# Final RMSNorm and output store moved into the last weight group of the second feed-forward phase (encoder layer, 8 cores)

## Chip, cores and metric

One Trainium2 chip, 8 cores, all running the same program on their own share of the data. The metric is the device time in microseconds of the slowest core.

## The reference, cut to what matters

One encoder layer runs over two groups of requests: first half-step feed-forward (FFN1), a mixer (convolution group and recurrent group), cross attention over memory tokens, second half-step feed-forward (FFN2), and then a final RMSNorm whose result is the output.

```
def rms_norm(x, g):
    y = x * lax.rsqrt(jnp.mean(x * x, axis=-1, keepdims=True) + EPS)
    return y * g

def swiglu(x, w_gate, w_up, w_down):
    return (jax.nn.silu(x @ w_gate) * (x @ w_up)) @ w_down

    ...
    x = x + 0.5 * swiglu(rms_norm(x, w['ffn2_norm']), w_gate, w_up, w_down)   # (1024 -> 2816 -> 1024)
y_prompt = rms_norm(xp, final_norm)
y_sample = rms_norm(xs, final_norm)
```

Each core has 2112 tokens (one prompt stream of 2048 frames and two sample streams of 32), each of 1024 float32 features.

## The kernel before

**Data.** The residual `xres` stays in on-chip memory for the whole kernel, as 17 tiles of 128 tokens by 1024 features in float32 (the last tile has 64 real rows). A small scheduler class records for every operation which keys it reads and writes and turns that into semaphore waits. Each engine executes its own list strictly in the order in which the program text issued it; nothing is reordered later. For DMAs issued by SyncE (SP) the same holds: one list, in order. `S.barrier()` makes every engine wait for everything issued so far.

**FFN2** is the function `ffn_phase` (called for FFN1 too). The 22 blocks of 128 hidden features are split into six weight groups, five of four blocks and a last one of two. The 2112 tokens are split into five token groups, four of 512 tokens (four tiles) and one of 128 (one tile, t=16). The 30 items are (weight group, token group) pairs, weight group outermost, so items 25 to 29 are the last weight group. The loop issues `GU(i+1)` and then `DOWN(i)`:

- `GU(i)`: for each block of the group, 8 matmuls into the bank `pg` (L367), 8 into `pu` (L371), a Silu on ScalarE (ACT, L374) and a multiply on VectorE (DVE, L376) that writes `hT`. `hT` has one buffer for even and one for odd items; `pg` and `pu` have two banks each.
- `DOWN(i)`: for each token tile of the item and each half of the 1024 features, one matmul per block of the group into `pd` (L394; four in most groups, two in the last), then one DVE operation that adds 0.5 times `pd` into `xres` (L398). `pd` has two banks, so TensorE can be two halves ahead of DVE. An item of four tiles has eight such halves.

In DVE's list the two multiplies of `GU(i+1)` therefore stand ahead of the eight adds of `DOWN(i)`, and those ahead of the multiplies of `GU(i+2)`. After the last item comes a barrier.

**The final phase** is `final_phase`: it loads the final gain into `gb` (128 partitions by 1024), runs `norm_stats` over all 17 tiles (per tile one Square with accumulation on ACT, L298; per four tiles one Ln, L300, and one Exp, L302), then per tile one DVE operation that multiplies by the reciprocal root and the gain into one of two buffers `yb` (L1060), and a store of 512 KB issued by SP. With two buffers, the operation of tile t waits until the store of tile t-2 has landed.

Of the kernel before, what the change touches and what calls it, by code (L numbers as in the profile page):

```python
# [7 lines left out]
F32 = mybir.dt.float32  # L8
BF16 = mybir.dt.bfloat16
AF = mybir.ActivationFunctionType  # L10
ALU = mybir.AluOpType
AX = mybir.AxisListType

D = 1024
# [6 lines left out]
NT = 17  # L21
# [3 lines left out]
EPS = 1e-6  # L25
# [184 lines left out]
def build_nc(stop_after=None):  # L210
    nc = bass.Bass("TRN2", target_bir_lowering=False)

    def din(name, shape):
        return nc.dram_tensor(name, list(shape), F32, kind="ExternalInput").ap()

    def dout(name, shape):
        return nc.dram_tensor(name, list(shape), F32, kind="ExternalOutput").ap()
# [8 lines left out]
    w2g = din("w2g", [D, FF]); w2u = din("w2u", [D, FF]); w2d = din("w2d", [FF, D])  # L226
# [11 lines left out]
    y_out = dout("y_out", [T, D])  # L238
# [7 lines left out]
    with ExitStack() as st:  # L246
        S = Sched(nc, st)

        def sb(ctx, name, shape, dt):
            return ctx.enter_context(nc.sbuf_tensor("sb_" + name, list(shape), dt))  # L250
# [4 lines left out]
        def A(fn, r, w, **k):  # L255
            return S.op("act", fn, reads=r, writes=w, **k)

        def V(fn, r, w, **k):
            return S.op("dve", fn, reads=r, writes=w, **k)
# [4 lines left out]
        def P(fn, r, w, signal=True):  # L264
            return S.op("pe", fn, reads=r, writes=w, signal=signal)

        xres = sb(st, "xres", [128, NT, D], F32)
# [6 lines left out]
        sqj = sb(st, "sqj", [128, D], BF16)  # L274
# [13 lines left out]
        tile_rows = lambda t: 64 if t == 16 else 128  # L288

        def load_gain(g_dram):  # L290
            S.dma("sp", gb[:], g_dram.partition_broadcast(128), "ld_gb", writes=["gb"])

        def norm_stats():
            for t0 in range(0, NT, 4):
                t1 = min(NT, t0 + 4)
                ck = t0 // 4
                for t in range(t0, t1):
                    A(lambda e, t=t: e.activation(out=sqj[:], in_=xres[:, t, :], func=AF.Square, accum_out=ss[:, t:t + 1]),  # L298
                      [("x", t), ("xpad",)], ["sqj", ("ss", t)])
                A(lambda e, t0=t0, t1=t1: e.activation(out=lnt[:, t0:t1], in_=ss[:, t0:t1], func=AF.Ln, bias=EPS, scale=1.0 / D),  # L300
                  [("ss", t) for t in range(t0, t1)], [("lnt", ck)])
                A(lambda e, t0=t0, t1=t1: e.activation(out=rstd[:, t0:t1], in_=lnt[:, t0:t1], func=AF.Exp, scale=-0.5), [("lnt", ck)], [("rstd", ck)])  # L302

        def norm_tile_T(t, pT, pTkey, dst_ap, dst_keys, par):
            V(lambda e: e.scalar_tensor_tensor(out=xnb[par][:], in0=xres[:, t, :], scalar=rstd[:, t:t + 1], in1=gb[:],  # L305
                                               op0=ALU.mult, op1=ALU.mult),
              [("x", t), ("xpad",), ("rstd", t // 4), "gb"], ["xnb"])
            for k in range(KC):
                P(lambda e, k=k: e.transpose(out=pT[:, k * 128:(k + 1) * 128], in_=xnb[par][:, k * 128:(k + 1) * 128], identity=idb[:]),  # L309
                  ["xnb", "idb"], [pTkey], signal=(k == KC - 1))  # L310
            A(lambda e: e.copy(out=dst_ap, in_=pT[:, 0:1024].rearrange("p (k t) -> p k t", k=KC)), [pTkey], dst_keys)  # L311

        def ffn_phase(tag, g_dram, wg_d, wu_d, wd_d):
            GF = 4
            groups = []
            f0 = 0
# [5 lines left out]
            tgs = [(0, 512), (512, 512), (1024, 512), (1536, 512), (2048, 128)]  # L322
            with ExitStack() as ph:
# [15 lines left out]
                def load_group(gi, after=()):  # L339
                    f0, gf = groups[gi]  # L340
                    s = gi % NS
                    S.dma("pool", wgs[s][:, :, 0:gf * 128], wg_v[:, :, f0 * 128:(f0 + gf) * 128], f"ldwg{s}", writes=[("wg", tag, s)], reads=list(after))
                    S.dma("pool", wus[s][:, :, 0:gf * 128], wu_v[:, :, f0 * 128:(f0 + gf) * 128], f"ldwu{s}", writes=[("wu", tag, s)])
                    S.dma("pool", wds[s][:, 0:gf, :], wd_v[:, f0:f0 + gf, :], f"ldwd{s}", writes=[("wd", tag, s)])
# [4 lines left out]
                norm_stats()  # L349
                for t in range(NT):  # L350
                    norm_tile_T(t, pT[t % 2], ("pT", tag, t % 2), xnT[:, :, t * 128:(t + 1) * 128], [("xnT", tag, t)], t % 2)

                items = [(gi, ti) for gi in range(len(groups)) for ti in range(len(tgs))]

# [26 lines left out]
                def DOWN(i):  # L381
                    gi, ti = items[i]
                    f0, gf = groups[gi]
                    s = gi % NS
                    c0, n = tgs[ti]
                    tiles = list(range(c0 // 128, (c0 + n) // 128))
                    par = i % 2
                    for t in tiles:
                        lc = t * 128 - c0
                        for dh in range(2):  # L390
                            b = dcount[0] % 2
                            dcount[0] += 1
                            for fi in range(gf):
                                P(lambda e, fi=fi, b=b, lc=lc, dh=dh: e.matmul(pd[b][:, :], lhsT=hT[par][:, fi, lc:lc + 128],  # L394
                                                                              rhs=wds[s][:, fi, dh * 512:(dh + 1) * 512],
                                                                              start=(fi == 0), stop=(fi == gf - 1)),
                                  [("hT", tag, par, fi), ("wd", tag, s)], [("pd", tag, b)], signal=(fi == gf - 1))
                            V(lambda e, b=b, t=t, dh=dh: e.scalar_tensor_tensor(out=xres[:, t, dh * 512:(dh + 1) * 512], in0=pd[b][:, :], scalar=0.5,  # L398
                                                                               in1=xres[:, t, dh * 512:(dh + 1) * 512], op0=ALU.mult, op1=ALU.add),
                              [("pd", tag, b), ("x", t)], [("x", t)])  # L400
                    if ti == len(tgs) - 1 and gi + NS < len(groups):
                        load_group(gi + NS)

                GU(0)
                for i in range(len(items)):
                    if i + 1 < len(items):
                        GU(i + 1)
                    DOWN(i)
                S.barrier()

        def conv_phase(ymc):
# [354 lines left out]
        def mixer_phase():  # L766
            with ExitStack() as mph:
                ymc = sb(mph, "ymc", [128, 4, TP], BF16)
                conv_phase(ymc)
                hgrn_phase(ymc)  # L770
# [271 lines left out]
        if os.environ.get("MK_SKIP_FFN1") != "1":  # L1042
            ffn_phase("f1", n_ffn1, w1g, w1u, w1d)
        if stop_after != "ffn1":
            if os.environ.get("MK_SKIP_MIX") != "1":
                mixer_phase()
            if stop_after != "mix":
                attn_phase()
                if stop_after != "attn":
                    ffn_phase("f2", n_ffn2, w2g, w2u, w2d)  # L1050

        def final_phase():
            with ExitStack() as ph:
                yb = [sb(ph, f"yb{i}", [128, D], F32) for i in range(2)]
                load_gain(n_final)
                norm_stats()
                for t in range(NT):
                    par = t % 2
                    rows = tile_rows(t)
                    V(lambda e, t=t, par=par: e.scalar_tensor_tensor(out=yb[par][:], in0=xres[:, t, :], scalar=rstd[:, t:t + 1], in1=gb[:],  # L1060
                                                                    op0=ALU.mult, op1=ALU.mult),
                      [("x", t), ("xpad",), ("rstd", t // 4), "gb"], [("yb", par)])
                    S.dma("sp", y_out[t * 128:t * 128 + rows, :], yb[par][0:rows, :], f"st_y{par}", reads=[("yb", par)])

        def dump_x():
            for t in range(NT):
                rows = tile_rows(t)
                S.dma("sp", y_out[t * 128:t * 128 + rows, :], xres[0:rows, t, :], "st_dbg", reads=[("x", t)])

        if stop_after in ("ffn1", "mix", "attn", "ffn2"):  # L1070
            dump_x()
        else:
            final_phase()
        S.build()
    return nc

# [68 lines left out]
```

How the kernel before makes its waits and increments, by code:

```python
            def f(e):  # L192
                for ent in prog[name]:
                    if ent[0] == "wait":
                        e.wait_ge(ent[1], ent[2])
                    else:
                        ins = ent[1](e)
                        if ent[2] is not None:
                            ins.then_inc(ent[2], ent[3])
```

## Time and profile before

| what | us |
|---|---|
| median of 2 timed runs | 2497.12 (2495.15 to 2499.09) |
| the profiled execution's own time | 2497.23 |
| span of its slowest core (core 7), first to last instruction | 2495.7 |
| spans of the eight cores | 2483.6 to 2495.7 |

The span leaves 1.53 us of the execution's own time outside. In the rows PE is TensorE's matmuls, PEld its weight loads, DVE VectorE, ACT ScalarE, SPq the DMAs issued by SyncE. Times are in us from the start of the span.

### The profile page before, as it was taken

Reading aid. Unit: us, or ns where it says so; the run is one execution under the profiler, and the core shown is the slowest. Engines: PE = TensorE matmul, PEld = TensorE weight load, DVE = VectorE, ACT = ScalarE, POOL = GpSimd, SP = SyncE. Lnnn points to the kernel's source line nnn. Section 1 sums busy time; section 2 is a strip of 40 time slices with the busy share of each in tenths; the row PEclk is TensorE's granted clock in tenths of the full one; section 3 lists DMA queues with packets and bytes.
Section 4 is the critical chain, followed back from the end, with each engine's and each line's share of the span. In section 5 each row is a group of like instructions: output and inputs, shape, how many; then the busy total and the mean of one; then the engine's idle time right before and its main releaser. Section 6 shows DMA issues by size and latency. Waiting matters only on the chain.

```text
span 2495.7 us, 26387 instructions; the slowest of 8 cores (2483.6 to 2495.7 us)
## 1 busy us (share of the span) xinstructions
PE 1814.3 (73%) x9354; PEld 836.2 (34%) x9354; DVE 859.3 (34%) x1199; ACT 697.3 (28%) x1242; POOL 55.8 (2%) x80
## 2 busy tenths in 40 slices
PE   0699999996677771565746534477763999999991
PEld 0344444442333340232322212233332444444440
DVE  1343343446321211334343420133333334343345
ACT  4201111112332234424344243233435111111103
POOL 0000000000000000000000000000000000000000
PEclk9999999999788885787868666688875999999996
DMA  9212312201100008000000019200007031131003
GB/s 210 40 15 37 51 24 28 26 1 19 26 1 0 1 4 126 0 1 1 1 1 0 5 39 162 44 1 1 1 1 110 1 51 27 25 51 18 9 1 148
DMA packets 53617, 81.43 MB, mean 33 GB/s; under 512 B 3035, under 2 KB 34523, under 8 KB 53489
## 3 DMA queue, kind: packets, MB, share of 16 engines
q0 software_dynamic: 42288, 53.48, 15.0%
q1 hardware_dynamic: 11201, 26.26, 3.3%
q8 instruction: 78, 1.28, 0.2%
q14 instruction: 50, 0.41, 0.1%
HBM read 121.49 MB, written 11.72 MB: 53 GB/s over the span
## 4 chain that ended last, share of the span: by engine, by line
PE 65%; ACT 13%; DVE 10%; issue 6%; DMA 3%; SPq 1%; another core or an unknown queue 1%; ACTq 0%; DVEq 0%; POOL 0%; POOLq 0%
PE ps_pd_f L394 13%; PE ps_pg_f L367 13%; PE ps_pu_f L371 13%; PE ps_c_pc L503 5%; ACT sb_sqj L298 3%; PE ps_hb L738 3%; DVE sb_xnb L305 3%; PE ps_a_pA L1029 2%; PE ps_a_pA L895 2%; PE ps_hb L633 1%; PE ps_pT_f L309 1%; PE ps_c_pp L476 1%; DVE sb_xres L398 1%; DMA sb_gb<-n_ffn 1%; ACT L655 1%
## 5 line engine op out<-in xcount | busy, mean ns | idle before, releaser
L394 PE MATMUL ps_pd_f<-sb_wd_f,sb_hT_f 128*128 128x512 bf16 x1496 | 372.0, 378 | 21.4 <-DVE sb_xres L398 13.9
L374 ACT ACTIVATE sb_sg_f<-ps_pg_f 128x512 f32<-128x512 f32 (+1 forms) x220 | 117.3, 533 | 892.5 <-PE ps_pg_f L367 873.4
L367 PE MATMUL ps_pg_f<-sb_xnT_f,sb_wg_f 128*128 128x512 bf16 (+1 forms) x1760 | 362.5, 349 | 0.0
L371 PE MATMUL ps_pu_f<-sb_xnT_f,sb_wu_f 128*128 128x512 bf16 (+1 forms) x1760 | 359.7, 347 | 0.0
L398 DVE SCALAR_TENSOR_TENSOR sb_xres<-ps_pd_f,sb_xres 128x512 f32<-128x512 f32 x408 | 281.1, 692 | 111.9 <-PE ps_pd_f L394 109.3
L376 DVE TENSOR_TENSOR sb_hT_f<-sb_sg_f,ps_pu_f 128x512 bf16<-128x512 f32 (+1 forms) x220 | 133.7, 608 | 512.4 <-PE ps_pu_f L371 483.4
L367 PEld LDWEIGHTS ps_pg_f<-sb_xnT_f,sb_wg_f 128*128 128x128 bf16 x1760 | 160.5, 98 | 170.4 <-issue 3.3
L371 PEld LDWEIGHTS ps_pu_f<-sb_xnT_f,sb_wu_f 128*128 128x128 bf16 x1760 | 159.4, 98 | 166.7 <-issue 1.2
L394 PEld LDWEIGHTS ps_pd_f<-sb_wd_f,sb_hT_f 128*128 128x128 bf16 x1496 | 125.4, 96 | 255.2 <-issue 149.2
L305 DVE SCALAR_TENSOR_TENSOR sb_xnb<-sb_xres,sb_rstd,sb_gb 128x1024 bf16<-128x1024 f32 x85 | 109.0, 1282 | 247.7 <-PE ps_c_pT L309 60.8
L309 PE MATMUL ps_pT_f<-sb_idb,sb_xnb 128*128 128x128 bf16 x272 | 34.4, 306 | 123.7 <-DVE sb_xnb L305 110.5
L503 PE MATMUL ps_c_pc<-sb_ubf,sb_dg 128*128 128x512 bf16 (+1 forms) x620 | 117.2, 351 | 9.5 <-DVE sb_ubf L483 5.6
L298 ACT ACTIVATE sb_sqj<-sb_xres 128x1024 bf16<-128x1024 f32 x102 | 107.4, 1053 | 55.8 <-DMA sb_xres<-x_in 13.9
L738 PE MATMUL ps_hb<-sb_wout,sb_ymc 128*128 128x512 bf16 (+1 forms) x136 | 62.0, 510 | 56.3 <-DVE sb_ymh L733 56.3
L895 PE MATMUL ps_a_pA<-sb_a_xg,sb_wq 128*128 128x512 bf16 (+1 forms) x320 | 88.9, 376 | 6.4 <-ACT sb_a_xg L311 6.4
L645 PE MATMUL ps_hb<-sb_h_xg,sb_win 128*128 128x512 bf16 (+1 forms) x480 | 87.4, 344 | 5.1 <-ACT sb_sgate L651 5.1
L503 PEld LDWEIGHTS ps_c_pc<-sb_ubf,sb_dg 128*128 128x128 bf16 x620 | 55.0, 102 | 67.3 <-issue 11.4
L677 PE MATMUL ps_hb<-sb_idb,sb_kd 128*128 128x128 bf16 (+1 forms) x68 | 10.6, 264 | 82.5 <-DVE sb_kd L664 82.5
L309 PEld LDWEIGHTS ps_pT_f<-sb_idb,sb_xnb 128*128 128x128 bf16 x272 | 26.3, 137 | 131.7 <-issue 131.7
L309 PE MATMUL ps_hb<-sb_idb,sb_xnb 128*128 128x128 bf16 x136 | 30.7, 271 | 49.4 <-DVE sb_xnb L305 33.2
L1029 PE MATMUL ps_a_pA<-sb_wo,sb_oT 128*128 128x512 bf16 (+1 forms) x272 | 61.3, 387 | 4.1 <-ACT sb_oT L1019 4.1
L645 PEld LDWEIGHTS ps_hb<-sb_h_xg,sb_win 128*128 128x128 bf16 x480 | 41.1, 99 | 51.0 <-issue 5.7
(189 smaller groups left out, 1670.8 us busy)
## 6 DMA issues: line engine op xcount, KB each, us to landing
sb_xres<-x_in SPq DMA_DIRECT2D x4, 2048.0 KB, 26.8
y_out<-sb_yb SPq DMA_DIRECT2D x16, 512.0 KB, 2.7
sb_wg_f<-w1g POOLq DMA_DIRECT2D x5, 1024.0 KB, 12.5
sb_wu_f<-w1u POOLq DMA_DIRECT2D x5, 1024.0 KB, 17.9
sb_wd_f<-w1d POOLq DMA_DIRECT2D x5, 1024.0 KB, 10.1
sb_wg_f<-w2g POOLq DMA_DIRECT2D x5, 1024.0 KB, 11.7
sb_wu_f<-w2u POOLq DMA_DIRECT2D x5, 1024.0 KB, 16.4
sb_wd_f<-w2d POOLq DMA_DIRECT2D x5, 1024.0 KB, 9.2
```

What stands on the lines that cost most here:

```text
L298: A(lambda e, t=t: e.activation(out=sqj[:], in_=xres[:, t, :], func=AF.Square, accum_out=ss[:, t:t + 1]), [("x", t), ("xpad",)], ["sqj", ( ...
L305: V(lambda e: e.scalar_tensor_tensor(out=xnb[par][:], in0=xres[:, t, :], scalar=rstd[:, t:t + 1], in1=gb[:], op0=ALU.mult, op1=ALU.mult), ...
L367: P(lambda e, k=k, fi=fi, b=b: e.matmul(pg[b][:, 0:n], lhsT=wgs[s][:, k, fi * 128:(fi + 1) * 128], rhs=xnT[:, k, c0:c0 + n], start=(k == 0 ...
L371: P(lambda e, k=k, fi=fi, b=b: e.matmul(pu[b][:, 0:n], lhsT=wus[s][:, k, fi * 128:(fi + 1) * 128], rhs=xnT[:, k, c0:c0 + n], start=(k == 0 ...
L374: A(lambda e, b=b: e.activation(out=sg[b][:, 0:n], in_=pg[b][:, 0:n], func=AF.Silu), [("pg", tag, b)], [("sg", tag, b)])
L376: V(lambda e, b=b, fi=fi: e.tensor_tensor(out=hT[par][:, fi, 0:n], in0=sg[b][:, 0:n], in1=pu[b][:, 0:n], op=ALU.mult), [("sg", tag, b), (" ...
L394: P(lambda e, fi=fi, b=b, lc=lc, dh=dh: e.matmul(pd[b][:, :], lhsT=hT[par][:, fi, lc:lc + 128], rhs=wds[s][:, fi, dh * 512:(dh + 1) * 512] ...
L398: V(lambda e, b=b, t=t, dh=dh: e.scalar_tensor_tensor(out=xres[:, t, dh * 512:(dh + 1) * 512], in0=pd[b][:, :], scalar=0.5, in1=xres[:, t, ...
L503: P(lambda e, cc=cc, j=j: e.matmul(pc[cc][:, 0:L], lhsT=dg[:, cc * 31 + j, :], rhs=ubf[:, cc, j:j + L], start=(j == 0), stop=(j == 30)), U ...
L645: P(lambda e, k=k, h=h, bi=bi, coff=coff: e.matmul(bk[bi][:, 0:n], lhsT=win[:, k, coff + h * 128:coff + (h + 1) * 128], rhs=xg[:, k, 0:n], ...
L738: P(lambda e, c=c, lhs=lhs, dh=dh, pb=pb: e.matmul(pb[0:rows, :], lhsT=lhs, rhs=wout[:, c, dh * 512:(dh + 1) * 512], start=(c == 0), stop= ...
L895: P(lambda e, k=k, c=c, pb=pb: e.matmul(pb[:, 0:n], lhsT=wq[:, k, c * 128:(c + 1) * 128], rhs=xg[:, k, 0:n], start=(k == 0), stop=(k == KC ...
```

## The change

`ffn_phase` gets a flag `final`, set for FFN2. With it, a gain tile `gb2`, statistics `ss2`, `ln2`, `rs2` and the two `yb` buffers are made in FFN2's memory, and the gain is loaded after FFN2's own norm has been issued. After the `DOWN` of each item of the last weight group, `final_tail` issues the norm and the stores of that item's token tiles: four tiles for items 25 to 28, one for item 29. `final_phase` is no longer called.

```
+                if final:
+                    gb2 = sb(ph, "gb2", [128, D], F32)
+                    ...
+                    yb = [sb(ph, f"yb{i}", [128, D], F32) for i in range(2)]
+                    S.dma("sp", gb2[:], n_final.partition_broadcast(128), "ld_gb2", writes=["gb2"])
+
+                def final_tail(ti):
+                    c0, n = tgs[ti]
+                    t0, t1 = c0 // 128, (c0 + n) // 128
+                    for t in range(t0, t1):
+                        A(lambda e, t=t: e.activation(out=sqj[:], in_=xres[:, t, :], func=AF.Square, accum_out=ss2[:, t:t + 1]),
+                          [("x", t)], ["sqj", ("ss2", t)])
+                    A(lambda e: e.activation(out=ln2[:, t0:t1], in_=ss2[:, t0:t1], func=AF.Ln, bias=EPS, scale=1.0 / D),
+                      [("ss2", t) for t in range(t0, t1)], [("ln2", ti)])
+                    A(lambda e: e.activation(out=rs2[:, t0:t1], in_=ln2[:, t0:t1], func=AF.Exp, scale=-0.5), [("ln2", ti)], [("rs2", ti)])
+                    for t in range(t0, t1):
+                        par = t % 2
+                        rows = tile_rows(t)
+                        V(lambda e, t=t, par=par: e.scalar_tensor_tensor(out=yb[par][:], in0=xres[:, t, :], scalar=rs2[:, t:t + 1], in1=gb2[:],
+                                                                        op0=ALU.mult, op1=ALU.mult),
+                          [("x", t), ("rs2", ti), "gb2"], [("yb", par)])
+                        S.dma("sp", y_out[t * 128:t * 128 + rows, :], yb[par][0:rows, :], f"st_y{par}", reads=[("yb", par)])
 ...
                     if i + 1 < len(items):
                         GU(i + 1)
                     DOWN(i)
+                    if final and items[i][0] == len(groups) - 1:
+                        final_tail(items[i][1])
                 S.barrier()
 ...
-                    ffn_phase("f2", n_ffn2, w2g, w2u, w2d)
+                    ffn_phase("f2", n_ffn2, w2g, w2u, w2d, final=(stop_after not in ("ffn1", "mix", "attn", "ffn2")))
 ...
-        else:
-            final_phase()
```

## Rows read from the trace of the kernel before

**Rows 1.** Busy time by stretch: FFN2, its last group, the final phase
```profile
2350.00:2400.00 50.00, 49.58 (x268) 22.09 (x267) 23.27 (x36) 4.69 (x10) 0.00 (x0) 1.00 0.00 1
2400.00:2450.00 50.00, 41.21 (x196) 15.78 (x194) 28.04 (x43) 4.20 (x9) 0.00 (x0) 1.00 0.00 1
2450.00:2495.70 45.70, 0.00 (x0) 0.00 (x0) 21.65 (x17) 22.36 (x45) 0.00 (x0) 0.53 0.52 201
```
Columns: stretch, its length, busy us (and instructions) of PE, PEld, DVE, ACT, POOL, then the granted TensorE clock as a share of full speed, the DMA engines' busy share, GB/s.

**Rows 2.** Timeline of the last weight group: start, length, engine, line, operation
```profile
2407.48 2.22 DVE L398 SCALAR_TENSOR_TENSOR sb_xres<-ps_pd_f,sb_xres 128x512 f32<-128x512 f32 x3
...
2412.75 1.89 PE L367 MATMUL ps_pg_f<-sb_xnT_f,sb_wg_f 128*128 128x512 bf16 x8
2413.09 0.69 DVE L398 SCALAR_TENSOR_TENSOR sb_xres<-ps_pd_f,sb_xres 128x512 f32<-128x512 f32 x1 [0.31 <-PE ps_pd_f L394]
...
2418.30 0.60 ACT L374 ACTIVATE sb_sg_f<-ps_pg_f 128x512 f32<-128x512 f32 x1 [2.86 <-PE ps_pg_f L367]
...
2419.93 0.69 DVE L376 TENSOR_TENSOR sb_hT_f<-sb_sg_f,ps_pu_f 128x512 bf16<-128x512 f32 x1 [2.77 <-PE ps_pu_f L371]
2420.53 2.22 DVE L398 SCALAR_TENSOR_TENSOR sb_xres<-ps_pd_f,sb_xres 128x512 f32<-128x512 f32 x3
...
2433.58 2.22 DVE L398 SCALAR_TENSOR_TENSOR sb_xres<-ps_pd_f,sb_xres 128x512 f32<-128x512 f32 x3
...
2441.36 0.29 DVE L376 TENSOR_TENSOR sb_hT_f<-sb_sg_f,ps_pu_f 128x128 bf16<-128x128 f32 x1 [0.96 <-PE ps_pd_f L394]
2441.56 2.22 DVE L398 SCALAR_TENSOR_TENSOR sb_xres<-ps_pd_f,sb_xres 128x512 f32<-128x512 f32 x3
...
2448.01 0.59 PE L394 MATMUL ps_pd_f<-sb_wd_f,sb_hT_f 128*128 128x512 bf16 x2 [0.41 <-DVE sb_xres L398]
2448.77 0.69 DVE L398 SCALAR_TENSOR_TENSOR sb_xres<-ps_pd_f,sb_xres 128x512 f32<-128x512 f32 x1 [0.32 <-PE ps_pd_f L394]
```

**Rows 3.** Timeline of the final phase, ACT and DVE
```profile
2453.66 1.06 ACT L298 ACTIVATE sb_sqj<-sb_xres 128x1024 bf16<-128x1024 f32 x1
2454.63 0.19 ACT L298 ACTIVATION_READ_ACCUMULATOR sb_sqj<-sb_xres 128x1 f32 x1
2454.89 1.28 ACT L300 ACT_TABLE_LOAD   x1
...
2456.48 0.20 ACT L302 ACTIVATE sb_rstd<-sb_lnt 128x4 f32<-128x4 f32 x1
...
2456.87 2.48 DVE L1060 SCALAR_TENSOR_TENSOR sb_yb<-sb_xres,sb_rstd,sb_gb 128x1024 f32<-128x1024 f32 x2 [7.40 <-ACT sb_rstd L302]
...
2461.09 2.54 DVE L1060 SCALAR_TENSOR_TENSOR sb_yb<-sb_xres,sb_rstd,sb_gb 128x1024 f32<-128x1024 f32 x2 [1.74 <-DMA y_out<-sb_yb]
...
2490.49 1.29 DVE L1060 SCALAR_TENSOR_TENSOR sb_yb<-sb_xres,sb_rstd,sb_gb 128x1024 f32<-128x1024 f32 x1 [1.57 <-DMA y_out<-sb_yb]
```

**Rows 4.** Chain that ended last, one step of the final phase
```profile
2458.23 2.77 DMA y_out<-sb_yb
```

**Rows 5.** DMA issues: count, KB each, median us from issue to landing
```profile
sb_gb<-n_ffn SPq DMA_DIRECT2D x1, 512.0 KB, 5.9
...
y_out<-sb_yb SPq DMA_DIRECT2D x16, 512.0 KB, 2.7
mk_out<-sb_kvo SPq DMA_DIRECT2D x2, 512.0 KB, 8.6
```

**Rows 6.** Timeline of FFN2: its first matmuls, one DOWN of four blocks
```profile
1931.52 3.26 PE L367 MATMUL ps_pg_f<-sb_xnT_f,sb_wg_f 128*128 128x512 bf16 x8
...
1934.62 1.89 PE L371 MATMUL ps_pu_f<-sb_xnT_f,sb_wu_f 128*128 128x512 bf16 x8
1934.86 1.28 ACT L374 ACT_TABLE_LOAD   x1 [2.03 <-PE ps_pg_f L367]
...
2371.81 8.00 PE L394 MATMUL ps_pd_f<-sb_wd_f,sb_hT_f 128*128 128x512 bf16 x32
```

**Rows 7.** Busy time by stretch of one us, after the last matmul (columns as rows 1)
```profile
2452.00:2453.00 1.00, 0.00 (x0) 0.00 (x0) 0.00 (x0) 0.91 (x3) 0.00 (x0) 1.00 0.31 107
2453.00:2454.00 1.00, 0.00 (x0) 0.00 (x0) 0.00 (x0) 0.91 (x3) 0.00 (x0) 0.56 0.04 16
```

More of the change, by code:

```diff
@@ L311, in norm_tile_T, with ffn_phase @@
             A(lambda e: e.copy(out=dst_ap, in_=pT[:, 0:1024].rearrange("p (k t) -> p k t", k=KC)), [pTkey], dst_keys)
-        def ffn_phase(tag, g_dram, wg_d, wu_d, wd_d):
+        def ffn_phase(tag, g_dram, wg_d, wu_d, wd_d, final=False):
             GF = 4
@@ L351, in ffn_phase @@
                     norm_tile_T(t, pT[t % 2], ("pT", tag, t % 2), xnT[:, :, t * 128:(t + 1) * 128], [("xnT", tag, t)], t % 2)
+                if final:
+                    gb2 = sb(ph, "gb2", [128, D], F32)
+                    ss2 = sb(ph, "ss2", [128, NT], F32)
+                    ln2 = sb(ph, "ln2", [128, NT], F32)
+                    rs2 = sb(ph, "rs2", [128, NT], F32)
+                    yb = [sb(ph, f"yb{i}", [128, D], F32) for i in range(2)]
[16 more added lines that the diff above has]
+                        S.dma("sp", y_out[t * 128:t * 128 + rows, :], yb[par][0:rows, :], f"st_y{par}", reads=[("yb", par)])
                 items = [(gi, ti) for gi in range(len(groups)) for ti in range(len(tgs))]
```

## The prediction

> **What bounds the kernel now.** I read the busy time by stretch first [rows 1]. From 2350 to 2400 TensorE is busy 49.58 of 50 us; from 2400 to 2450, where the last weight group lies, 41.21 of 50; after 2450 it does nothing for 45.7 us, while DVE has 17 operations (21.65 us) and ACT 45 (22.36 us). So FFN2 is bound by TensorE, its last group is not quite, and the final phase is a chain of its own.
>
> Then the timeline of the last group [rows 2]. A DOWN of this group has two matmuls per half instead of four, so DVE's adds set the pace: the eight adds of item 25 start at 2407.48 and the last of them at 2413.09, 5.61 us later, and three adds take 2.22 us (0.77 each with the gap). The next item's adds start at 2420.53, so one item takes 13.05 us. The row of 2412.75 shows that TensorE starts the next GU 0.34 us before the last add starts. The last add of the phase ends at 2448.77 + 0.69 = 2449.46.
>
> Then the timeline and the chain of the final phase [rows 3, 4]. From 2456.87 the pairs of L1060 start 4.22 us apart (2461.09): 2.48 us for two, then a wait for the store, which lands 2.77 us after its issue. Eight waits of this kind pace the 17 tiles, and from the start of the last L1060 (2490.49) to the end of the span (2495.7) it is 5.21 us. In all 2495.7 - 2449.46 = 46.24 us lie behind FFN2. That is what the change can remove at most, less one tile's tail.
>
> **What is removed, added and moved.** Removed at the end: the barrier between the phases, 46.24 us of chain. Moved into the last group: 17 Squares with their reads, 5 Ln, 5 Exp, 17 DVE operations, 17 stores, one gain load. Added: table loads on ACT. Silu and Ln/Exp alternate now, and the rows show a load of 1.28 us in either direction [rows 3, 6]: four before the Ln of items 25 to 28 and three before the Silus of items 27, 28 and 29, seven in place of one. Item 29's tail follows item 28's without a Silu between, so it has none.
>
> The point on which all depends is DVE's list. The tail's DVE operations stand behind the adds of their item and ahead of the multiplies of the GU after next, and the next item's adds stand behind those. DVE can't step over them. So while DVE waits for the tail's reciprocal root, TensorE finishes its GU, fills both `pd` banks and stops. What one tail adds is therefore the whole way from the last add to the next multiply, less what TensorE would have needed anyway:
>
> - eight adds, start of first to start of last 5.61, the last 0.69 [rows 2];
> - to ACT 0.19, taken equal to the way back (Exp ends 2456.68, L1060 starts 2456.87);
> - last Square, its read, table load, Ln, Exp, to the start of L1060: 2456.87 - 2453.66 = 3.21 [rows 3]. The first three Squares run beside the adds: a tile is complete every 1.5 us and a Square with its read takes 1.24 (2453.66 to the load at 2454.89 is 1.23). They cost nothing while the adds are the cover;
> - four L1060: 4.22 + 2.54 less the 0.09 by which neighbours overlap (2.48 for two of 1.29) = 6.67. It includes the wait for the first store. Across tails the `yb` buffers have long been free;
> - two multiplies, each 0.60 from start to start (2419.93 to 2420.53) [rows 2]: 1.20.
>
> Together 5.61 + 0.69 + 0.19 + 3.21 + 6.67 + 1.20 = 17.57 us from adds to adds, in place of 13.05: +4.52 for item 25's tail and +4.52 for item 26's. Item 27's tail comes ahead of the small GU of item 29, whose multiplies take 0.20 each (2441.36 to 2441.56): 5.61 + 0.69 + 0.19 + 3.21 + 6.67 + 0.40 = 16.77 where the kernel needed 2441.56 - 2433.58 = 7.98: +8.79. Item 28's adds thus start at 2441.56 + 17.83 = 2459.39. Its tail has no GU beside it: 5.61 + 0.69 + 0.19 + 3.21 + 6.67 = 16.37, to 2475.76. Item 29's two adds: 0.77 + 0.69 = 1.46, to 2477.22. Its tail, one Square and no table load: 0.19 + (3.21 - 1.28 = 1.93) = 2.12, to 2479.34, and from there as now 5.21, to 2484.55. That is 11.15 us less than 2495.7. Of the 46.24 us about 35 come back, because the DVE chain of the norm is laid in line with the adds instead of beside them.
>
> The Silu behind each tail is late but covered. After item 25's tail ACT is done with Exp 0.19 + 3.02 us after the last add ends at 2413.78, at 2416.99; load and Silu end at 2418.9, the second Silu starts about 0.6 later than the 2418.30 of now. DVE wants it only when L1060 is through, near 2423.8. Without that cover it would cost the 0.6 us. The gain load is 512 KB issued by SP right behind FFN2's own gain, which lands after 5.9 us [rows 5]; the final gain is first needed 500 us later, and what it could take from the weight loads there is bounded by those 5.9 us; I take 0, since the first matmuls stand behind ACT's 17 Squares and the transposes, not behind weights. SP has only waits for `yb` in this stretch, so the stores pass nothing.
>
> **TensorE's clock.** After the last matmul (2448.01 + 0.59 = 2448.60 [rows 2]) the granted clock stayed 1.00 until 2453 and was 0.56 in the next microsecond, then at 1.2 GHz [rows 7]. In the changed kernel TensorE stops for 5.3 us twice (both `pd` banks full 7.8 us after GU's start; next add at 12.3, freed bank at 13.1) and for about 9.5 us before item 28's adds. The first two stops barely outlast the 4.4 us of this row, the third is twice as long. Price from below: 0, as DVE sets the pace. From above: a DOWN with four matmuls per half at 2.4 GHz takes 8.00 us [rows 6], as much as two per half at 1.2 GHz, against 6.30 here: 1.7 for each of the DOWNs of items 26, 27 and 28, 5.1; and a GU wholly at 1.2 GHz takes 13.8 in place of 6.9 and its last multiply then comes 2.4 us late. Together 7.5. The first eight matmuls of FFN2 took 3.26 where the next eight took 1.89 [rows 6], so the low level lasted only some 2.8 us of work before it rose. I take 2.0: one DOWN in full and a little of another. Sum: 2484.55 + 2.0 = 2486.55 for the span, + 1.53 outside = 2488.1 against 2497.23 of the profiled execution. The median is 0.11 lower than that execution: **2488.0 us**, 0.4% faster.
>
> The Trainium skill, "TensorE: Matmul & The Clock Gate", section "HAM oscillation", says that a pause ahead of each tile's burst of matmuls lets the clock fall so that every burst starts cold. By that rule all three pauses would be paid: up to 7.5 in place of my 2.0, so 2493.5. Rows 7 show the fall, but only after 4.4 us, which is why I don't charge the two short pauses in full.
>
> **Rivals.**
> (a) *Clock low throughout the three resumed DOWNs and one GU*: 2488.0 - 2.0 + 7.5 = 2493.5. For it: the length of the pauses. Against: the quick rise in rows 6.
> (b) *A table switch costs more than its load*, because ACT's pipeline must run empty first. In rows 3 the read ends at 2454.82 and the load starts at 2454.89, so 0.07 is all that shows. If each of the four on the path cost one load's time more, 4 x 1.28 = 5.1: 2493.1. The Trainium skill, "ScalarE: Activation LUTs", section "What ACT_TABLE_LOAD costs", gives about 1.38 us of drain on top of 1.28 of load; by it the four would cost 5.5 and the time be 2493.5. The trace contradicts it here.
> (c) *Slower: the stores land late.* In the tail, the third L1060 waits for the first store, and all of DVE's list stands behind it. Landing takes 2.77 now, but 512 KB stores that ran beside weight loads took 8.6 [rows 5]. At that, four tails and the end cost 5 x 5.8 = 29: 2517. It decides from a landing of 2.77 + 9.1/5 = 4.6 us on. Against: no weight load is in flight in the last group (DMA share 0.00 [rows 1]), and the stores are now spread out.
> (d) *The tails hide fully*: DVE finds time between adds and TensorE never stops. Then the end is 2449.46 + 0.19 + 1.93 + 5.21 = 2456.8, + 1.4 = 2458.2, still within 2%. For it: DVE is busy only 28 of 50 us there. Against: DVE's order.
> That the change doesn't do what it says isn't one: the flag is true in the normal build and `final_phase` is not called.
>
> **How the numbers follow.** Forecast 0.76, with an own range of 2484.5 to 2491.5; (a) 0.09; (b) 0.05; (c) 0.04; (d) 0.02; something else 0.04. The two timed runs of before lie 3.9 us apart. The range 2483.5 to 2494.5 takes in the forecast, (a) and (b) and leaves out (c), (d) and the rest. A measurement of this kernel can tell about 2% from no change, 50 us. No case reaches that: the removed chain is 46.24 us in all, and (c) costs 20. So faster by over 2% 0.01, within 2% 0.98, slower 0.01.
>
> **What would show it.** Right: adds of L398 start 17.5 us apart in items 25 to 27, the last matmul stands near 2476, DVE's longest idle in the last group is ended by the Exp of the tail, about 1.6 us more by the store's landing, seven table loads of 1.28, the last L1060 near 2481. Granted clock below 1.00 in the stop before item 28's adds. Wrong: an add-to-add distance near 13 (d), above 19 with the third L1060 waiting over 3 us (c), an idle gap of ACT above 1 us ahead of its table loads (b), half-speed matmuls in a whole GU (a).

## The result and the profile after

The changed kernel takes 2492.58 us in the median, against 2498.41 us for the kernel before in runs taken alongside. The ratio is 0.9983 (95% interval 0.9975 to 0.9991), which is 4.2 us of 2497 (2.2 to 6.2). The medians are over all timed runs, while the ratio is one of means over those that are left when runs of the chip's slower state are set aside. I had forecast 9.1 us. The direction came out as forecast, and so did most of the mechanism; the forecast was more than twice the measured gain.

The slowest core of the profiled execution is core 2, with a span of 2491.3 us. Its busy time by stretch, with the same columns as [rows 1]; the first two stretches hold items 25 to 29, from the adds of item 25 on:

```profile
2409.00:2442.00 33.00, 24.23 (x98) 8.66 (x96) 20.47 (x26) 17.34 (x28) 0.00 (x0) 0.95 0.24 96
2442.00:2480.80 38.80, 14.97 (x64) 4.22 (x64) 24.72 (x31) 14.31 (x25) 0.00 (x0) 0.71 0.30 119
2480.80:2491.30 10.50, 0.00 (x0) 0.00 (x0) 1.98 (x2) 1.56 (x4) 0.00 (x0) 0.50 0.28 89
```

The final phase of 46 us is gone, and 10.5 us are left behind the last adds. But the last weight group, in which TensorE was busy 41 of 50 us in [rows 1], now has a stretch of 38.8 us (the second row) in which it is busy for only 15, at a mean granted clock of 0.71.

DVE's timeline of the changed kernel shows the reason. L423 is the add (L398 before), L373 the final scaling (L1060 before), L401 the multiply (L376 before):

```profile
2409.18 2.22 DVE L423 SCALAR_TENSOR_TENSOR sb_xres<-ps_pd_f,sb_xres 128x512 f32<-128x512 f32 x3
...
2414.79 0.69 DVE L423 SCALAR_TENSOR_TENSOR sb_xres<-ps_pd_f,sb_xres 128x512 f32<-128x512 f32 x1 [0.31 <-PE ps_pd_f L419]
...
2418.84 2.48 DVE L373 SCALAR_TENSOR_TENSOR sb_yb<-sb_xres,sb_rs,sb_gb 128x1024 f32<-128x1024 f32 x2 [3.35 <-ACT sb_rs L369]
...
2423.05 2.50 DVE L373 SCALAR_TENSOR_TENSOR sb_yb<-sb_xres,sb_rs,sb_gb 128x1024 f32<-128x1024 f32 x2 [1.74 <-DMA y_out<-sb_yb]
...
2425.47 1.28 DVE L401 TENSOR_TENSOR sb_hT_f<-sb_sg_f,ps_pu_f 128x512 bf16<-128x512 f32 x2
2426.66 1.49 DVE L423 SCALAR_TENSOR_TENSOR sb_xres<-ps_pd_f,sb_xres 128x512 f32<-128x512 f32 x2
...
2444.82 1.49 DVE L423 SCALAR_TENSOR_TENSOR sb_xres<-ps_pd_f,sb_xres 128x512 f32<-128x512 f32 x2
...
2462.75 1.49 DVE L423 SCALAR_TENSOR_TENSOR sb_xres<-ps_pd_f,sb_xres 128x512 f32<-128x512 f32 x2
...
2480.10 1.49 DVE L423 SCALAR_TENSOR_TENSOR sb_xres<-ps_pd_f,sb_xres 128x512 f32<-128x512 f32 x2
...
2483.60 1.28 DVE L373 SCALAR_TENSOR_TENSOR sb_yb<-sb_xres,sb_rs,sb_gb 128x1024 f32<-128x1024 f32 x1 [2.02 <-ACT sb_rs L369]
```

Read the brackets: DVE stands 3.35 us until ACT's Exp and 1.74 us until the store has landed, and only then come the two multiplies and the next adds. The adds of items 25 to 29 start 17.48, 18.16, 17.93 and 17.35 us apart, where the kernel before has 13.05, 13.05, 7.98 and 6.21 (the first three in [rows 2]). What TensorE does meanwhile:

```profile
2421.36 1.03 PE L419 MATMUL ps_pd_f<-sb_wd_f,sb_hT_f 128*128 128x512 bf16 x4
2427.49 3.71 PE L419 MATMUL ps_pd_f<-sb_wd_f,sb_hT_f 128*128 128x512 bf16 x8 [5.11 <-DVE sb_xres L423]
```

It fills both `pd` banks (four matmuls), stands for 5.11 us until an add frees one, and then needs 3.71 us for eight matmuls. The granted clock is 0.50 from 2427.47, where TensorE resumes, to 2430.88.

**The measure used below** is the time from the first add of item 25 to the end of the span. Everything the change touches but its gain load lies in it, and it varies by at most 1.2 us over the eight cores of a run, while the start of those adds scatters from 2395.4 to 2407.5 us over the cores of the kernel before and from 2396.1 to 2409.2 of the changed one. The median over the cores is 87.95 us before (87.15 to 88.22) and 82.15 us after (82.02 to 82.37): 5.8 us less, inside the interval of the timed runs.

A second number from the same timelines needs explaining: from the start of the last scaling to the end of the span it is 5.1 to 5.2 us on every core of the kernel before and 7.7 to 7.8 on every core of the changed one. The store lands as fast as before (2.9 us for the last one), so something stands behind it. The closing instructions, all outside the groups that count as busy (L195 is a wait on a semaphore, L202 the end of the program; duration in ns, then first and last start):

```profile
L195 SPq EVENT_SEMAPHORE  x77: 17/17/17, 2442.5 to 2491.0; - x77
L202 POOLq DRAIN  x1: 1698/1698/1698, 2488.0 to 2488.0; - x1
L202 SPq DRAIN  x1: 7/7/7, 2491.1 to 2491.1; - x1
```

The same in the kernel before:

```profile
L202 POOLq DRAIN  x1: 1698/1698/1698, 2450.0 to 2450.0; - x1
L202 SPq DRAIN  x1: 7/7/7, 2495.4 to 2495.4; - x1
```

POOL's drain of 1.70 us started over 45 us ahead of the end of the kernel before; now it starts at 2488.0, when the last store lands. And SP goes on working through waits until 2491.0. In the kernel before SP's closing list starts at 2492.42, and 41 of its 53 waits are through when the last store lands at 2494.80.

### The profile page after: what moved, and what is told of

It reads as the page before. It is cut to its first block, busy times and chain, and to the rows that moved or that the text cites. A ratio compares the mean times of both kernels' runs of the same rounds, so it can differ in the third digit from the quotient of the medians.

```text
span 2491.3 us, 26406 instructions; the slowest of 8 cores (2478.1 to 2491.3 us)
## 1 busy us (share of the span) xinstructions
PE 1820.7 (73%) x9354; PEld 837.4 (34%) x9354; DVE 858.0 (34%) x1199; ACT 705.6 (28%) x1248; POOL 55.8 (2%) x80
## 4 chain that ended last, share of the span: by engine, by line
PE 65%; ACT 14%; DVE 10%; issue 6%; DMA 3%; another core or an unknown queue 1%; ACTq 0%; DVEq 0%; SPq 0%; POOL 0%; POOLq 0%
PE ps_pd_f L419 14%; PE ps_pg_f L392 13%; PE ps_pu_f L396 13%; PE ps_c_pc L530 5%; PE ps_hb L765 3%; ACT sb_sqj L298 3%; DVE sb_xnb L305 3%; PE ps_a_pA L1056 2%; PE ps_a_pA L922 2%; DMA sb_xres<-x_in 2%; PE ps_hb L660 1%; PE ps_pT_f L309 1%; PE ps_c_pp L503 1%; DVE sb_xres L423 1%; ACT L682 1%
## 5 line engine op out<-in xcount | busy, mean ns | idle before, releaser
L419 PE MATMUL ps_pd_f<-sb_wd_f,sb_hT_f 128*128 128x512 bf16 x1496 | 377.2, 382 | 36.7 <-DVE sb_xres L423 29.5
L423 DVE SCALAR_TENSOR_TENSOR sb_xres<-ps_pd_f,sb_xres 128x512 f32<-128x512 f32 x408 | 281.5, 692 | 114.4 <-PE ps_pd_f L419 112.1
L401 DVE TENSOR_TENSOR sb_hT_f<-sb_sg_f,ps_pu_f 128x512 bf16<-128x512 f32 (+1 forms) x220 | 133.5, 608 | 500.4 <-PE ps_pu_f L396 472.7
L298 ACT ACTIVATE sb_sqj<-sb_xres 128x1024 bf16<-128x1024 f32 x85 | 89.5, 1053 | 44.0 <-DMA sb_xres<-x_in 12.3
## 6 DMA issues: line engine op xcount, KB each, us to landing
sb_wu_f<-w2u POOLq DMA_DIRECT2D x5, 1024.0 KB, 15.6
```

Source lines behind the costliest of these rows:

```text
L401: V(lambda e, b=b, fi=fi: e.tensor_tensor(out=hT[par][:, fi, 0:n], in0=sg[b][:, 0:n], in1=pu[b][:, 0:n], op=ALU.mult), [("sg", tag, b), (" ...
```

## The experiments

All are edits of the changed kernel but the fifth. The results, as medians over the eight cores of one profiled execution each:

| kernel | adds of item 25 to the end | last scaling to the end |
|---|---|---|
| before | 87.95 | 5.2 |
| changed | 82.15 | 7.7 |
| changed, no barrier at the end | 79.65 | 5.25 |
| changed, SP waits once | 80.8 | 6.37 |
| changed, TensorE kept busy | 79.0 | 7.7 |
| changed, four `yb` | 74.8 | 7.95 |
| before, with a barrier at the end | 90.1 | 7.7 |
| changed, scaling one item later | 71.9 | 7.7 |
| scaling in DVE's gaps, four `yb`, no barrier | 63.3 | 5.5 |

Only the last two of these kernels were timed often enough for a ratio; it stands with them.

**1. No barrier at the end.**

```
-                S.barrier()
+                if not final:
+                    S.barrier()
```

> The barrier behind FFN2 is left out of the changed kernel; all else stays. From the start of the last L373 to the end of the span the changed kernel takes 7.7 us on every core, the kernel before 5.2 on every core. Theory A (the end is longer because the barrier makes every engine, and SP's long list of waits, stand behind the landing of the last store): 5.2 again, and from the adds of item 25 to the end 79.7 in place of 82.15. Rival B (the store itself or the end of the program is slower): 7.7 stays and 82.15 stays.

Measured: 5.20 to 5.29 us behind the last scaling on the eight cores, and 79.65 us in all. Theory A holds to 0.1 us: the barrier of `ffn_phase`, which in the kernel before stood ahead of the final phase, stands behind the last store now and costs 2.5 us.

**2. SP waits once.** The barrier stays; the list of waits with which `build` closes SP's program leaves out those that the barrier has already made.

```
-            if c.count:
+            if c.count and self.waited["sp"].get(("chan", name), 0) < c.count:
                 self.prog["sp"].append(("wait", c.sem, c.count))
```

> The barrier stays, but SP's closing list of waits leaves out what SP has waited for in the barrier. In the changed kernel SP's last semaphore instruction starts 3.1 us after the last store has landed, and POOL's drain of 1.70 us starts at the landing too. Theory A1 (SP's second pass through all its waits is the longest thing behind the landing): the way from the last L373 to the end falls by about 1.2, from 7.7 to 6.5, where POOL's drain takes over. Rival A2 (the drains of the engines are what ends last): it stays at 7.7.

Measured: 6.34 to 6.41 us. The closing instructions of this kernel (core 3):

```profile
L202 POOLq EVENT_SEMAPHORE  x2: 17/17/17, 2494.7 to 2494.8; - x2
L202 SPq DRAIN  x1: 7/7/7, 2492.9 to 2492.9; - x1
L202 POOLq DRAIN  x1: 1698/1698/1698, 2493.0 to 2493.0; - x1
```

SP is at its end at once, and the kernel ends when POOL's drain does. So the 2.5 us are two things side by side: SP's second pass through 54 waits (50 DMA channels and four engines in this program; 3.1 us, most of them 50 ns from start to start, with one stop of 0.38 us), and beneath it POOL's drain. In the kernel before SP worked through most of that list while the last store was still under way. Taking the second pass away is worth 1.4 us; the other 1.1 us go only with the barrier.

**3. TensorE kept busy.** Matmuls whose result nobody reads, in the free bank `pg`, after the two halves of item 26, 27 and 28 for which there is a bank.

```
+                    nfill = {26: 16, 27: 16, 28: 22}.get(i, 0) if final else 0
...
+                            if nfill and t == tiles[1] and dh == 0:
+                                for q in range(nfill):
+                                    P(lambda e, q=q: e.matmul(pg[0][:, :], lhsT=wgs[s][:, q % KC, 0:128],
+                                                              rhs=xnT[:, q % KC, 0:512], start=True, stop=True), ...)
```

> Matmuls that compute nothing needed (16, 16 and 22 of 128x512 into the free pg bank) stand in TensorE's list where it waits for DVE in items 26, 27 and 28, sized to end before DVE is back. Theory C (the adds of items 26 to 28 come late because the clock falls in the pause): granted clock 1.00 from 2400 to the last matmul; the distance between the adds of items 26 and 27 falls from 18.2 to 17.5, of 27 and 28 from 17.9 to 16.8, of 28 and 29 from 17.35 to 16.4; from the adds of item 25 to the end 79.5 in place of 82.15. Rival D (Squares on ACT read the same memory as the adds and slow them): distances stay at 18.2, 17.9 and 17.35 at clock 1.00.

Measured: 79.0 us, and 17.45, 17.44, 16.64 and 16.28 us between the adds (core 5). The DOWNs of items 26 and 28 in this kernel (columns as [rows 1]):

```profile
2428.00:2433.00 5.00, 3.78 (x14) 1.06 (x15) 4.10 (x8) 3.11 (x5) 0.00 (x0) 1.00 0.08 33
...
2461.00:2468.00 7.00, 5.53 (x22) 1.47 (x21) 5.82 (x11) 3.58 (x7) 0.00 (x0) 1.00 0.33 133
```

and those of items 26, 27 and 28 in the changed kernel:

```profile
2428.00:2431.00 3.00, 2.91 (x8) 0.46 (x6) 1.97 (x4) 1.78 (x3) 0.00 (x0) 0.52 0.00 0
...
2445.00:2451.00 6.00, 5.22 (x12) 0.92 (x13) 4.28 (x7) 2.73 (x5) 0.00 (x0) 0.50 0.18 70
...
2459.00:2468.00 9.00, 4.30 (x10) 0.73 (x10) 6.60 (x10) 2.30 (x4) 0.00 (x0) 0.50 0.46 184
```

With the clock at 1.00 in the resumed DOWNs the distances are those of the prediction's steps to about 0.1 us, though ACT's Squares still run beside the adds: theory C, not D. All three pauses are paid, the two of 5.1 us and the one of 9.4: 82.15 - 79.0 = 3.1 us. (From 2450 to 2461 the clock of this kernel still dips, to a mean of 0.84, because the filler of item 28 waits for the late Silu; it is back before the adds start.)

**4. Four `yb` buffers.** `range(2)` becomes `range(4)` and `t % 2` becomes `t % 4`.

> Four yb buffers in place of two. Theory E (in each tail DVE stands 1.7 us for the landing of the first store, with all its list behind it): four L373 take 4.9 in place of 6.67, the wait for the store is gone, the four distances between adds fall by 1.75 each, and since TensorE's pause shrinks to 3.4 us the first two DOWNs may stay at full clock, another 0.6 each: from the adds of item 25 to the end 82.15 falls to between 74 and 75.3. Rival F (the stores can't be drained faster, the wait only moves to the last store): the distances fall but the end behind the last L373 grows by as much in total, 80 or more.

Measured: 74.8 us on six cores and 73.8 on the other two. DVE of core 4:

```profile
2417.00 4.87 DVE L373 SCALAR_TENSOR_TENSOR sb_yb<-sb_xres,sb_rs,sb_gb 128x1024 f32<-128x1024 f32 x4 [3.35 <-ACT sb_rs L369]
2421.79 1.28 DVE L401 TENSOR_TENSOR sb_hT_f<-sb_sg_f,ps_pu_f 128x512 bf16<-128x512 f32 x2
2422.99 2.23 DVE L423 SCALAR_TENSOR_TENSOR sb_xres<-ps_pd_f,sb_xres 128x512 f32<-128x512 f32 x3
```

The four scalings follow one another without a wait, the adds start 15.64 us after those of item 25 in place of 17.48, and the way behind the last scaling grows by 0.25 us only. Theory E, not F: the stage is 7.35 us shorter, and 4 x 1.74 = 7.0 of that are DVE's waits for a landing. On the two quicker cores the adds of item 27 start 15.6 us after those of item 26, on the six others 16.4. TensorE's first two pauses are 3.3 us long here on every core. On the six the clock fell 1.7 to 2.0 us after TensorE had resumed from the first, on the two it stayed at 1.00; after the second it was low on all eight. The DOWN of item 26 on one of the two (core 3) and on one of the six (core 4):

```profile
2425.00:2431.00 6.00, 5.02 (x21) 1.78 (x22) 4.03 (x6) 4.50 (x8) 0.00 (x0) 1.00 0.00 0
2424.00:2430.00 6.00, 5.46 (x17) 1.30 (x16) 4.56 (x7) 3.45 (x6) 0.00 (x0) 0.72 0.06 24
```

So the expectation that the first two DOWNs may stay at full clock came true for the first one alone, on two cores.

**5. The kernel before with one more barrier**, behind the final phase.

> The kernel before, with one barrier added behind its final phase, where nothing follows. Theory A (a barrier behind the last store, followed by SP's closing list, costs 2.5 us whatever the kernel): from the start of the last L1060 to the end of the span 5.2 becomes 7.7, and from the adds of item 25 to the end 88.0 becomes 90.5. Rival: 5.2 stays, and the 2.5 us belong to something else that the change brought.

Measured: 7.60 to 7.74 us behind the last L1060 on the eight cores, 90.1 us in all (89.7 to 90.6). The 2.5 us of the first experiment come with a barrier behind the last store in either kernel; the rest of the stage of 87.95 is as it was.

**6. The scaling one item later.** The same instructions; only the four L373 of an item and their stores stand behind the adds of the next item.

```
                     if final and items[i][0] == len(groups) - 1:
                         final_tail(items[i][1])           # Squares, Ln, Exp
+                        if items[i][1] > 0:
+                            final_scale(items[i][1] - 1)  # the L373 and stores of the item before
+                if final:
+                    final_scale(len(tgs) - 1)
```

> The changed kernel with the same instructions; only the four L373 of an item and its stores are issued one item later, behind the adds of the next item. ACT's part, both yb buffers and the barrier stay. Theory G (what gives the 35 us back is that DVE stands for the tail's Exp with the next multiplies and adds in its list behind it): nothing waits for the Exp any more. Adds of item 25 to 26 13.1 (as in the kernel before), 26 to 27 about 14.2, 27 to 28 about 13.4, 28 to 29 about 13.0 where the changed kernel has 17.5, 18.2, 17.9 and 17.35; from the adds of item 25 to the end 71 in place of 82.15, some 17 less than the kernel before: ratio 0.993. Rival H (the cost is the amount of work on DVE and ACT, table loads among it, not its place): above 79.

Measured: 71.9 us (71.8 to 73.0), ratio 0.9939 (0.9907 to 0.9972). DVE of core 2 (L426 is the add, L404 the multiply, L376 the scaling):

```profile
2416.47 0.69 DVE L426 SCALAR_TENSOR_TENSOR sb_xres<-ps_pd_f,sb_xres 128x512 f32<-128x512 f32 x1 [0.31 <-PE ps_pd_f L422]
2422.40 0.69 DVE L404 TENSOR_TENSOR sb_hT_f<-sb_sg_f,ps_pu_f 128x512 bf16<-128x512 f32 x1 [5.25 <-ACT sb_sg_f L402]
2423.30 0.69 DVE L404 TENSOR_TENSOR sb_hT_f<-sb_sg_f,ps_pu_f 128x512 bf16<-128x512 f32 x1 [0.21 <-PE ps_pu_f L399]
2423.91 2.22 DVE L426 SCALAR_TENSOR_TENSOR sb_xres<-ps_pd_f,sb_xres 128x512 f32<-128x512 f32 x3
...
2430.12 2.47 DVE L376 SCALAR_TENSOR_TENSOR sb_yb<-sb_xres,sb_rs,sb_gb 128x1024 f32<-128x1024 f32 x2
```

The scalings wait for no Exp (the row of 2430.12 has no bracket). The distances are 13.05, 14.1, 13.3 and 13.8 us (on cores 5 and 7 the third is 14.0 and 14.2, as the clock fell there after a pause of 1.6 to 1.8 us that the other six have as well). The work on ACT and DVE is the same, table loads among it, and 10.2 us are gone by its place in DVE's list alone: theory G, not H. The row of 2422.40 also shows that the late Silu costs nothing even with no scaling to cover it: the first multiply comes 5.25 us after the last add, behind two table loads, but the second waits for TensorE (the row of 2423.30), and the adds start 13.05 us after those of item 25.

**7. A version from these findings.** The scalings of item 25 stand two and two ahead of the two multiplies of item 28's GU, those of item 26 likewise in item 29's GU, the others behind the last adds; Ln and Exp stand behind the next GU's Silus; four `yb`; no barrier at the end.

```
                         A(... Silu ...)
+                        if final and i >= 28:
+                            final_scale(i - 28, 2 * fi, 2 * fi + 2)
                         V(... multiply ...)
...
                         GU(i + 1)
+                    if final and i >= 26:
+                        final_rs(i - 26)                  # Ln and Exp
                     DOWN(i)
```

> A version built from the theories: the four L373 of item 25 stand two and two ahead of the two multiplies of item 28's GU, those of item 26 in the same places of item 29's GU, the rest behind the last adds; Ln and Exp of an item stand behind the next GU's Silus; four yb buffers; no barrier at the end. Theory G with A and E: adds 25 to 26 13.1, 26 to 27 13.1, 27 to 28 11.6, 28 to 29 6.4, then nine L373 in a row at 1.21 each and 5.2 behind the last: 60.5 from the adds of item 25 to the end, up to 62 where the clock falls; 27 less than the kernel before and 21 less than the changed one: ratio 0.989 to the kernel before. Rival F (stores can't be drained at one per 1.21 us): the nine L373 take up to 2.1 each, 68.

Measured: 63.3 us (62.9 to 63.6), ratio to the kernel before 0.9923 (0.9896 to 0.9950), which doesn't overlap with the changed kernel's 0.9975 to 0.9991. DVE of core 2 (L433 the add, L411 the multiply, L381 the scaling):

```profile
2428.03 2.47 DVE L381 SCALAR_TENSOR_TENSOR sb_yb<-sb_xres,sb_rs,sb_gb 128x1024 f32<-128x1024 f32 x2
2431.49 0.69 DVE L411 TENSOR_TENSOR sb_hT_f<-sb_sg_f,ps_pu_f 128x512 bf16<-128x512 f32 x1 [0.99 <-ACT sb_sg_f L407]
2432.09 2.48 DVE L381 SCALAR_TENSOR_TENSOR sb_yb<-sb_xres,sb_rs,sb_gb 128x1024 f32<-128x1024 f32 x2
2434.48 0.68 DVE L411 TENSOR_TENSOR sb_hT_f<-sb_sg_f,ps_pu_f 128x512 bf16<-128x512 f32 x1
2435.08 2.22 DVE L433 SCALAR_TENSOR_TENSOR sb_xres<-ps_pd_f,sb_xres 128x512 f32<-128x512 f32 x3
...
2456.71 9.76 DVE L381 SCALAR_TENSOR_TENSOR sb_yb<-sb_xres,sb_rs,sb_gb 128x1024 f32<-128x1024 f32 x8
2466.76 1.28 DVE L381 SCALAR_TENSOR_TENSOR sb_yb<-sb_xres,sb_rs,sb_gb 128x1024 f32<-128x1024 f32 x1 [0.28 <-DMA y_out<-sb_yb]
```

The distances are 13.05, 13.27, 12.5 and 7.5 us; four scalings of 4.9 us in all cost 0.2 us in the second, because they fill the two gaps of 2.7 us in which DVE waited for TensorE. It is 24.7 us off the stage where I expected 27. Of the 2.8 us by which 60.5 was missed, 0.9 are item 28's (12.5 for 11.6: its first multiply waits 0.67 us for a Silu behind a table load, and the last add ahead of it comes 0.35 us late), 1.1 item 29's (7.5 for 6.4: TensorE has stood for 5.25 us, and the mean granted clock is 0.80 from 2440 to 2457), 0.2 item 27's, and about 0.6 lie behind item 29's adds, where nine scalings and stores follow one another. Eight scalings in a row take 1.22 us each, and only the ninth waits, 0.28 us, for a store (on core 0 none does), so rival F falls again.

## Why the prediction was wrong, and where it was right

The forecast gain was 9.15 us within the stage (11.15 from the steps less 2.0 for the clock), measured are 5.8. By steps:

- **The step that failed** is the last one of the sum: from the start of the last L1060 to the end of the span "from there as now 5.21". It is 7.7: I took the 5.21 for a property of the store. It was a property of what else stood behind the store in the kernel before. The change lets the barrier of `ffn_phase` fall behind the last store, and I wrote that barrier down only as removed ("the barrier between the phases") and never asked where it goes. Experiments 1 and 2 show the 2.5 us and its two parts, experiment 5 shows them in the kernel before.
- **The term that was mis-sized** is the clock: 2.0 taken, 3.1 measured by experiment 3. Rows 7 had suggested that the two short pauses might not be paid; they were. The price of one DOWN at the low level, 1.7, was too high: the eight adds of items 26, 27 and 28 took 6.32, 6.89 and 6.66 us from first to last start in place of 5.61, so 0.7, 1.3 and 1.05. But all three were paid, where my 2.0 stood for little more than one. No whole GU was paid, as I had reasoned from rows 6: the clock was back at 1.00 by 2431 in the first case, by 2452 in the second and by 2469 in the third.
- With the clock held up and the 2.5 us taken off, the stage is 79.0 - 2.5 = 76.5 us, where the steps had given 2484.55 - 2407.48 = 77.1. So the rest is right to 0.6 us: 17.48 for 17.57 between items 25 and 26, 16.64 for 16.77 and 16.28 for 16.37 further on, from item 29's first add to its scaling 3.50 for 3.58. The account: 2.5 + 1.1 - 0.6, and 0.3 because core 7, from which I read 88.22, is the top of 87.15 to 88.22: 3.3 us, the difference of 9.15 and 5.8.
- The Exp wait (3.35) and the store wait (1.74, where I had written "about 1.6") stand where the prediction put them. Of the 46 us removed 40 came back; experiments 4, 6 and 7 show how much of that was due to the place and the waits: with the same arithmetic experiment 7 has 18.9 us less in the stage than the changed kernel, 2.2 of them behind the last scaling.
- The Silu behind a tail is late and costs nothing, as predicted; that it would cost 0.6 us without its cover was not so (experiment 6). [Rows 2] already had the reason: the multiply of 2419.93 waits for TensorE's `pu`, over 1 us after the Silu of 2418.30 has ended. The final gain's load costs nothing: from the issue of FFN2's own gain to the first matmul of GU it is 62.3 to 62.7 us on the cores of both kernels.
- Rival (b), a dearer table switch, is contradicted by all seven loads: ahead of each of them ACT stands for 0.02 to 0.08 us, and the instruction behind it starts 0.01 us after it. In the tail of item 25 the read ends at 2416.78 and the load starts at 2416.86; the Exp ends at 2418.66 and the load towards Silu starts at 2418.67.

```profile
2416.59 0.19 ACT L365 ACTIVATION_READ_ACCUMULATOR sb_sqj<-sb_xres 128x1 f32 x1
2416.86 1.28 ACT L367 ACT_TABLE_LOAD   x1
...
2418.45 0.21 ACT L369 ACTIVATE sb_rs<-sb_ln 128x4 f32<-128x4 f32 x1
2418.67 1.28 ACT L399 ACT_TABLE_LOAD   x1
```

- Rival (c), late stores, didn't come true (2.6 to 3.6 us to landing on core 2, 2.75 in the median), but its place did: what stands behind a store's landing in this kernel is DVE's whole list, and behind the last one the end of the program. "The last matmul near 2476" was a slip: the matmuls of item 29 fill their two banks as soon as item 28's adds free them, so the last two started at 2470.25 and 2470.47.
- All three pauses were paid (experiment 3), as the rule of the Trainium skill that I had weighed says ("TensorE: Matmul & The Clock Gate", section "HAM oscillation"). In this kernel's trace the rule holds, and my discount was wrong; but bursts starting cold cost here only what DVE's pace doesn't hide, 3.1 us and not the ceiling of 7.5. With the pauses of 3.3 us of experiment 4 it holds for most bursts only: after the first pause the clock stayed at 1.00 on two cores of eight.

That the stage's 5.8 us appear as 4.2 in the timed ratio is within its interval, and the single runs show where most of the difference comes from. The ratio is one of means, and of the changed kernel's 36 executions behind it two, of 2509.05 and 2510.28 us, lie 13 us or more above all the others. The medians of the executions behind the ratio are 2497.68 and 2492.10 us, 5.6 us apart. Nothing ahead of the last group differs between the kernels but the gain load.

## What to carry to other kernels

Moving a phase beside another saves only what doesn't stand in an engine's list ahead of what the other engines need: put the moved operations where that engine already waits (here two gaps of 2.7 us per item), one item after the operations that feed them, and give them enough buffers that they never wait for a landing. When a phase is moved, follow each barrier and closing wait as well as each instruction: one that was harmless in the middle is paid in full when nothing but the last store stands ahead of it. And a sum of steps from one profiled execution can be right to half a microsecond in seventy, as long as its last step, "and from there as now", is taken apart like the others.

## What the runs showed of the hardware that was not expected

A list of 54 waits whose semaphores have all been reached takes SP 3.1 us, 57 ns each in the mean (50 from start to start, but for one stop of 0.38 us in the list), although each row lasts 17 ns. POOL's drain at the end of the program takes 1.70 us although POOL did nothing in the last 170 us; it starts only when POOL's own last wait is through, so a barrier behind the last store puts it at the end of the kernel. And equal pauses don't always end alike: after a first pause of 3.3 us (four `yb`) the clock fell on six cores of one execution and stayed at 1.00 on two, which alone made these 1 us quicker, and after one of 1.6 to 1.8 us (scaling one item later) it fell on two cores and stayed on six.
